# Routed experts: a table of all slots written once, gated rows from VectorE, x1 kept in the odd sums

## What was changed

Each selected assignment gets an entry (token, weight) in a table in DRAM, at the place of its slot: VectorE picks the weights and the places out of the one-hot of the selection (`picked`), and GpSimd writes the 8-byte entries with 48 indirect DMAs of 128 entries each, in between the work for the first blocks. After the fourth block the table is loaded into SBUF, and from then on token numbers and weights are read from it. The slots of blocks 0 to 6 are still found in the old way. The rows of the experts, and those of the shared expert, leave PSUM through VectorE, multiplied by `gate2` there. The odd sums start with x1 instead of zeros, so the end has one addition per tile, and no gate.

```diff
-        gate2 = at("gate2", RX + 16 * KIB, [P, D])
+        gate2 = at("gate2", RH, [P, D])
@@ sync
                 q.dma_start(h2_v[:, i], h2[:, i % 2]).then_inc(s_h2st[i % 2], 16)
+                q.dma_start(ffn_v[1][:, i], x1[:, i]).then_inc(s_xst, 16)
...
-            for i in range(NT + 1):
-                q.dma_start(ffn_d[1][i * P:(i + 1) * P, :], zrow[:]).then_inc(s_zst, 16)
+            q.wait_ge(s_xst, 16 * NT)
+            q.wait_ge(s_ssr, NT)
+            q.dma_start(gate2[:], modrow(5)).then_inc(s_bc, 16)
@@ scalar: shared rows and rows_out are taken away
-                    a.activation(shy[t % 2][:].rearrange("c (n f) -> c n f", n=2),
-                                 ps[:, 4 + 2 * (t % 2):6 + 2 * (t % 2), :], ACT.Copy).then_inc(s_sy, 1)
...
-                    reached(act, s_e2, i - 1)
-                    reached(act, s_sc[b], 16 * stored)
-                    rows_out(b)
@@ tensor
-                    reached(pe, s_slot, i + 2)
-                    find_slots(i + 2, b)
+                    if isinstance(i, int):
+                        pe.wait_ge(s_slot, i + 2)
+                        find_slots(i + 2, b)
@@ vector
+            def picked(of, out):
+
+                for h in range(2):
+                    t4 = slice(4 * h, 4 * h + 4)
+                    shape = [P, NT // 2, NE, TOP_K]
+                    step(tt(eqv[:], eq6[:, t4], bc(of[:, t4].unsqueeze(3), shape), ALU.mult))
+                    step(v.tensor_reduce(out[:, t4], eqv[:].rearrange("c i e k -> c i k e"), AX.X, ALU.add))
+
+            def r_entry_weights():
+                dve.wait_ge(s_rc, 3)
+                picked(rs1, ent_w[:, :, :, 1])
+
+            def r_entry_places():
+
+                a_, b_ = pos6[:, 0], pos6[:, 1]
+                picked(dest, a_.rearrange("c (i k) -> c i k", k=TOP_K))
+                step(ts(b_, a_, 1.0 / P, -(P - 1.0) / (2 * P), ALU.mult, ALU.add))
...
+                v.scalar_tensor_tensor(place[:], b_, 1.0 - P * TB, a_, ALU.mult, ALU.add).then_inc(s_ent, 1)
...
+            def shared_rows(t):
+                dve.wait_ge(s_m2, t + 1)
...
+                tt(shy[t % 2][:].rearrange("c (n f) -> c n f", n=2), ps[:, 4 + 2 * (t % 2):6 + 2 * (t % 2), :],
+                   gate2[:].rearrange("c (n f) -> c n f", n=2), ALU.mult).then_inc(s_sy, 1)
...
-                        3: [r_ranks, r_weights], 4: [r_blocks], 6: [first_slots], 7: [second_slots]}
+                        3: [r_ranks, r_weights], 4: [r_blocks, r_entry_places], 6: [first_slots], 7: [second_slots]}
...
+                if i >= 2:
+                    shared_rows(i - 2)
...
                     reached(dve, s_esl, i)
-                    hidden(1 - b)
+                    early = isinstance(i, int)
+                    if not early:
+                        dve.wait_ge(s_tabd, 16 * (2 + NT * TOP_K))
+                    hidden(i - 1, 1 - b)
                     turned_low(i, b)
-                    reached(dve, s_slot, i + 2)
-                    hold(i, b)
-                    slots(i + 2, b)
+                    if early:
+                        dve.wait_ge(s_slot, i + 2)
+                        hold(i, b)
+                        slots(i + 2, b)
+                        if i + 3 <= 6:
+                            onehot(i + 3, 1 - b)
+                    new_expert(dve, i + 1, weights_low)
                     if not (isinstance(i, int) and i == 1):
+                        reached(dve, s_e2, i - 1)
                         reached(dve, s_sc[b], 16 * stored)
-                        pick_rows(i - 2, b)
-                    onehot(i + 3, 1 - b)
-                    new_expert(dve, i + 1, weights_low)
+                        rows_out(b)
...
-            for i in range(NT):
-                f = ffn1[:, i]
-                dve.wait_ge(s_x[i], 48)
-                step(tt(f, f, gate2[:], ALU.mult))
-                step.run(tt(x1[:, i], x1[:, i], f, ALU.add))
-            step.settle()
...
-                    step(tt(f, f, gate2[:], ALU.mult))
-                    tt(x1[:, i], x1[:, i], f, ALU.add).then_inc(s_x2, 1)
+                    dve.wait_ge(s_x[i], 48)
+                    tt(f, f, ffn1[:, i], ALU.add).then_inc(s_x2, 1)
@@ gpsimd
+            p.dma_start(tab_d.rearrange("(p t) w -> p t w", t=TB), tab[:]).then_inc(s_tabd, 16)
...
+            def enter(n0, n1):
+
+                gp.wait_ge(s_tabd, 16 * (1 + n0))
+                for n in range(n0, n1):
+                    i, k = n // TOP_K, n % TOP_K
+                    p.indirect_dma_start(out=tab_d, in_=ent[:, i, k, :], in_offset=None,
+                                         out_offset=bass.IndirectOffsetOnAxis(ap=place[:, n:n + 1], axis=0))\
+                     .then_inc(s_tabd, 16)
...
+            enter(0, 6)
             gp.wait_ge(s_slot, 1)
             gather(0)
+            enter(6, 14)
             gp.wait_ge(s_slot, 2)
             gather(1)
+            enter(14, 18)
...
+                    if isinstance(i, int):
+                        gp.wait_ge(s_slot, i + 3)
+                        gp.wait_ge(s_xgt, i + 1)
+                        gather(b)
+                        if i > 1:
+                            gp.wait_ge(s_ey, i - 1)
+                            scatter(b, ids[:, i - 2:i - 1])
+                        enter(*TURNS[i - 1])
+                        continue
                     reached(gp, s_xgt, i + 1)
+                    row_of_table(i + 2, slot_id[b])
...
+                if isinstance(i, int) and i == 4:
+                    gp.wait_ge(s_tabd, 16 * (1 + NT * TOP_K))
+                    p.dma_start(tab[:], tab_d.rearrange("(p t) w -> p t w", t=TB)).then_inc(s_tabd, 16)
+                    gp.wait_ge(s_tabd, 16 * (2 + NT * TOP_K))
+
+            TURNS = ((18, 25), (25, 33), (33, 41), (41, 48))
```

More of the change, by code:

```diff
@@ L83, in layer_kernel @@
     ROWS = SEQ + P
+    TB = MAX_BLOCKS + 4
     PIECE = 256
@@ L218, in layer_kernel @@
         pre = at("pre", RX + 28 * KIB, [P, NT, NE])
+        ent = at("ent", RX + 23 * KIB, [P, NT, TOP_K, 2], I32)
+        ent_w = ent[:].bitcast(F32)
+        place = at("place", RX + 23.375 * KIB, [P, NT * TOP_K], I32)
+        pos6 = at("pos6", RX + 23.5625 * KIB, [P, 2, NT * TOP_K])
+        eqv = at("eqv", RW + 32 * KIB, [P, NT // 2, NE, TOP_K])
         off = [RC]
@@ L251, in layer_kernel @@
         slot_w = [small(f"slot_w{b}", 1) for b in range(2)]
-        ids = small("ids", MAX_BLOCKS + 4, I32)
+        ids = small("ids", 8, I32)
+        tab = small("tab", [TB, 2], I32)
+        tab_w = tab[:].bitcast(F32)
         held_w = [small(f"held_w{b}", 1) for b in range(2)]
@@ L269, in layer_kernel @@
         blk_d = nc.dram_tensor("blk_d", [P], I32).ap()
+        tab_d = nc.dram_tensor("tab_d", [P * TB, 2], I32).ap()
         x_v = x.rearrange("b (c i) d -> (b c) i d", i=NT)
@@ L371, in layer_kernel @@
         s_zst = sem("spare_rows_stored")
+        s_xst = sem("x1_stored")
         s_zr = sem("zero_rows")
@@ L389, in layer_kernel @@
         s_id = sem("slot_terms")
-        s_rid = sem("scatter_ids_ready")
+        s_ent = sem("table_entries_ready")
+        s_tabd = sem("slot_table_written_and_read")
         s_tick = sem("waits_taken")
@@ L406, in layer_kernel @@
         s_even = s_ada0
-        s_fbc = sem("final_rows_loaded")
         s_x2 = sem("x2_ready")
@@ L544, in _ @@
                 q.dma_start(h2_v[:, i], h2[:, i % 2]).then_inc(s_h2st[i % 2], 16)
+                q.dma_start(ffn_v[1][:, i], x1[:, i]).then_inc(s_xst, 16)
             q.wait_ge(s_zr, 1)
-            q.dma_start(ffn_d[0][SEQ:ROWS, :], zrow[:]).then_inc(s_zst, 16)
-            for i in range(NT + 1):
-                q.dma_start(ffn_d[1][i * P:(i + 1) * P, :], zrow[:]).then_inc(s_zst, 16)
+            for f in ffn_d:
+                q.dma_start(f[SEQ:ROWS, :], zrow[:]).then_inc(s_zst, 16)
+            q.wait_ge(s_xst, 16 * NT)
+            q.wait_ge(s_ssr, NT)
+            q.dma_start(gate2[:], modrow(5)).then_inc(s_bc, 16)
             q.wait_ge(s_op, NT)
@@ L594, in _ @@
             q.wait_ge(s_syst[1], 16 * 4)
-            q.dma_start(gfin[:], bcast(g_final, P)).then_inc(s_fbc, 16)
-            q.dma_start(gate2[:], modrow(5)).then_inc(s_fbc, 16)
+            q.dma_start(gfin[:], bcast(g_final, P)).then_inc(s_bc, 16)
             def blocks_up_to(e):
@@ L812, in weights_high, with store_shared @@
                      .then_inc(s_whi, 1)
+            def store_shared(t):
+                act.wait_ge(s_sy, t + 1)
+                act.dma_start(ffn_v[0][:, t], shy[t % 2][:]).then_inc(s_syst[t % 2], 16)
             for i in range(NT + 1):
@@ L822, in _ @@
                     a.activation(sil[i % 2][:], ps[:, i % 2, 0:FE], ACT.Silu).then_inc(s_sl, 1)
[L823 to L827, removed]
-                    a.activation(shy[t % 2][:].rearrange("c (n f) -> c n f", n=2),
-                                 ps[:, 4 + 2 * (t % 2):6 + 2 * (t % 2), :], ACT.Copy).then_inc(s_sy, 1)
-                    act.wait_ge(s_sy, t + 1)
```

(120 more changed lines are left out.)

## The program it belongs to

```python
x = x + gate1 * y                                   # x1 in the kernel
h2 = modulate(rms_norm(x, g_ffn), shift2, scale2)
scores = sigmoid(h2 @ w_router)                     # group-limited top 6 of 64
w_sel = w_sel / sum(w_sel) * 2.5
ffn = swiglu(h2, ws1, ws3, ws2)                     # the shared expert
for e in experts:                                   # rows of h2 that chose e
    ffn[tok] += swiglu(h2[tok], w1[e], w3[e], w2[e]) * wt
x = x + gate2 * ffn
return rms_norm(x, g_final)
```

## Baseline

| | before |
|---|---|
| median of 3 runs | 1588.2 us (1586.25 to 1589.53) |
| the profiled execution | 1589.55 us, span 1587.8 us |
| TensorE busy | 1470.7 us (93%) |
| VectorE busy | 956.1 us (60%) |
| ScalarE busy | 594.9 us (37%) |
| GpSimd busy | 424.1 us (27%) |
| 560 to 640 us, routing and shared expert | TensorE busy 75.98 of 80 us |
| 760 to 1480 us, expert blocks | TensorE busy 720.00 of 720 us, VectorE 522.46, GpSimd 272.22, DMA 0.91 |
| 1480 to 1588 us, last blocks and final norm | TensorE busy 37.65 of 108 us, VectorE 68.20 |

### Its profile

The page is one execution under the profiler, slowest core; times in us unless marked ns, Lnnn a source line. Parts: engine busy times, 40 slices in busy tenths (PEclk is TensorE's granted clock), DMA queues, the critical chain, the costliest instruction groups (busy, mean ns, idle before and its releaser), DMA issues.

```text
span 1587.8 us, 24910 instructions
## 1 busy us (share of the span) xinstructions
PE 1470.7 (93%) x5963; PEld 923.0 (58%) x5964; DVE 956.1 (60%) x1897; ACT 594.9 (37%) x887; POOL 424.1 (27%) x496
## 2 busy tenths in 40 slices
PE   5898999999999999899999999999999999999930
PEld 3465444445444444577777777777777777777610
DVE  5364466510243264777787787677667777688739
ACT  5101001021311211555565565455445555566512
POOL 0891000000000000133333333333333334334410
PEclk9898999999999999899999999999999999999965
DMA  8531333310430341789899899889878789899763
GB/s 305 162 91 65 120 120 118 135 40 0 161 124 40 134 184 63 282 289 359 266 340 362 273 371 323 259 279 307 291 238 301 248 307 339 270 360 365 250 204 153
DMA packets 115429, 353.11 MB, mean 222 GB/s; under 512 B 22905, under 2 KB 59706, under 8 KB 90178
## 3 DMA queue, kind: packets, MB, share of 16 engines
q1 hardware_dynamic: 89482, 279.30, 46.0%
q0 software_dynamic: 24192, 68.71, 19.2%
q10 hardware_dynamic: 1720, 4.67, 0.8%
HBM read 310.21 MB, written 61.36 MB: 234 GB/s over the span
## 4 chain that ended last, share of the span: by engine, by line
PE 86%; DVE 6%; DMA 3%; issue 2%; ACT 1%; SPq 1%; ACTq 0%; DVEq 0%; POOLq 0%; POOL 0%
PE ps L1233 18%; PE ps L1005 15%; PE ps L1219 9%; PE ps L1217 9%; PE ps L1218 9%; PE ps L1082 6%; PE ps L1205 5%; PE ps L1161 3%; PE ps L964 2%; PE ps L921 2%; PE ps L1182 1%; PE ps L1224 1%; PE ps L1142 1%; DMA w2t<-in_w 1%; PE ps L1132 1%
## 5 line engine op out<-in xcount | busy, mean ns | idle before, releaser
L1713 DVE TENSOR_TENSOR w_parts<-w_raw,w_parts (+1 forms) x256 | 296.5, 1220 | 47.0 <-ACT w_parts L810 39.0
L1233 PE MATMUL ps<-w2t,hidT 128*128 x664 | 307.9, 607 | 4.7 <-ACT hidT L852 4.7
L1217 PE MATMUL ps<-w_parts,xgh 128*128 (+1 forms) x664 | 294.6, 444 | 5.9 <-DVE xgl L1704 5.9
L810 ACT ACTIVATE w_parts<-w_raw (+1 forms) x256 | 249.7, 1046 | 57.0 <-issue 36.1
L1219 PE MATMUL ps<-w_parts,xgl 128*128 (+1 forms) x664 | 262.2, 395 | 0.0
L1218 PE MATMUL ps<-w_parts,xgh 128*128 (+1 forms) x664 | 259.9, 391 | 0.0
L1005 PE MATMUL ps<-hT,win 128*128 128x512 f32 x576 | 251.4, 593 | 1.5 <-ACT U L699 0.8
L1233 PEld LDWEIGHTS ps<-w2t,hidT 128*128 128x128 f32 x664 | 120.3, 191 | 125.9 <-issue 125.9
L1905 POOL TENSOR_TENSOR pwt<-pwt 128x1 f32<-128x1 f32 x165 | 58.7, 356 | 477.8 <-DVE slot_id L1656 335.3
L1005 PEld LDWEIGHTS ps<-hT,win 128*128 128x128 f32 x576 | 107.9, 190 | 132.2 <-issue 131.0
L1882 POOL DMA_INDIRECT ffn_d<-yo,row_id x83 | 176.1, 2122 | 20.7 <-issue 20.4
(11 more groups left out here) (323 smaller groups left out, 1501.1 us busy)
## 6 DMA issues: line engine op xcount, KB each, us to landing
w_raw<-in_w SPq DMA_DIRECT2D x128, 1024.0 KB, 10.1
w2t<-in_w SPq DMA_DIRECT2D x64, 1024.0 KB, 11.7
wada<-in_w_ada SPq DMA_DIRECT2D x16, 1024.0 KB, 5.4
win<-in_w_in SPq DMA_DIRECT2D x18, 512.0 KB, 6.4
ada<-in_w_ada SPq DMA_DIRECT2D x4, 2048.0 KB, 17.1
ffn_d<-zrow SPq DMA_DIRECT2D x10, 512.0 KB, 5.0
ffn<-ffn_d SPq DMA_DIRECT2D x10, 512.0 KB, 9.1
x_tok<-in_x SPq DMA_DIRECT2D x8, 512.0 KB, 6.5
```

What stands on the lines that cost most here:

```text
L810: a.activation(w_parts[:, bass.ds(high_of(e) + n * (W13 // 4), W13 // 4)], raw[:, bass.ds(low_of(e) - W_LO + n * (W13 // 4), W13 // 4)], A ...
L1217: t.matmul(ps[:, b, :], xgh[b][:, k, :], high[:, :, k, :], start=(k == 0), stop=False)
L1233: mm = t.matmul(ps[:, bank + n, :], hidT[b][:, k, :], w[:, bass.ds(third(e) * FK + k, 1), n * 512:(n + 1) * 512], start=(k == 0), stop=(k ...
L1713: tt(w_parts[:, bass.ds(low, W13 // 4)], raw[:, bass.ds(low - W_LO, W13 // 4)], w_parts[:, bass.ds(high_of(e) + n * (W13 // 4), W13 // 4)] ...
```

## Measured

Slower: a run takes 1.9% more time than it did.

The kernel became slower: 1617.4 us (median of 4 runs, 1616.3 to 1617.9) against 1587.2 us of the kernel before (median of 4), a ratio of 1.0189 with a 95% interval of 1.0171 to 1.0206. The profiled execution's span went from 1587.8 to 1614.5 us, by 26.7 us.

A forecast was written before the change was run, and what follows sets the result against it. It took TensorE to bound the expert blocks, about 10.35 us each, with loads able to follow. Sum: 1588.2 - 15 (slot search) - 19 (end) - 3 (ScalarE) + 13 (picks) + 16 (table wait) = 1580 us, range 1561 to 1605.

The forecast's parts named there:

- three named costs: Picks before the first block, 13 us; TensorE standing for the late table, 16 us; a lower clock after it, 2 to 3.
- three named gains: Slot search off TensorE, 15 us; shorter end, about 19 us; ScalarE free of the shared rows, some 3 us.
- the third gain: Before the first block: ScalarE, free of the shared rows, gives back some 3 us.
- the cost of the picks: Before the first block: eight VectorE passes of about 1.7 us, 14 us with small steps; 13 us counted after slack.
- The wait for the table: Early blocks: GpSimd's writes exceed 10.35 us per block, the table comes late for the fifth block, TensorE stands some 16 us.
- the prediction's strongest rival: Early blocks: a table write costs 2.1 us, GpSimd falls some 30 us further behind, 1608 us; only slower overall given, 0.25.
- The slot search: From about the seventh block its products leave TensorE: 0.20 us in each of 77 blocks, 15 us gained.
- keeps its slack: Expert blocks: VectorE loses about 2.6 us of slot work per block and gains one eviction near 1.3 us.
- The end: After the last block: two VectorE operations per tile are left, starting at an estimated 1544; about 19 us go.

## Looking back

### Why the prediction was wrong

It forecast 1580 us, a gain of 8 us, and gave the slower side a chance of one in four. The kernel became slower by 30 us, and the range up to 1605 us missed too. The three named costs and two of the three named gains were there, but mis-sized; the third gain, 3 us from a freed ScalarE, did not show, and one new wait was overlooked. The step that failed most is the cost of the picks. The picks are the eight long VectorE passes that take each selected assignment's weight and place out of the one-hot of the selection, and with the gain from ScalarE they were to delay the first block by 10 us; it came 22.0 us later.

**The main cause is what it takes to make the table.** With the table's 48 indirect writes left out, the same kernel took 1602.5 us instead of 1617.4; with the picks left out as well, 1581.4. So the picks cost 21 us and the writes 15: without them the wait before the sixth block shrank by 18.8 us, but later blocks, which in that run gather other rows, took 5.9 us longer. With the table alone, and the rows left on ScalarE, it took 1624.0 us against 1586.2 before. Even without writes and picks it was only 5 us faster than before, where the three gains of the forecast come to 37: the load of the table still delayed the sixth block by 5 us, and the blocks from 7 to 81, which gather other rows there too, gave only 1.0 us.

- *The picks, 13 us forecast, and 3 us given back by a ScalarE that no longer copies the shared expert's rows.* The prediction took each of the eight passes, of 1,536 elements, at 1.7 us, from 1.27 us for 1,024 (in proportion, 1.9). The multiplications took 1.76 us, but the reductions, which read one element in six, took 2.85. It also let a little slack absorb part of the first pick; instead TensorE waited 8.82 us behind the first and 12.06 behind the second, against 0 and 1.75 before, and the eight matmuls after each wait took 3.7 us more together at a lower clock. Together that is 8.82 + 12.06 - 1.75 + 3.7 = 22.8 us. The runs agree: from the shared expert's second product of its first tile, which stands ahead of the picks, to the first block it took 105.4 us with the picks, 82.2 with picks and writes left out, and 80.7 in the kernel before. So the picks cost 23.1 us there, and with the shared rows on VectorE instead of ScalarE nothing came back, but 1.6 us were added. The Trainium skill, page "SBUF — State Buffer", section "Door 1: The DMA port swizzle", says that an access which crosses to another line of 16 bytes pays a penalty; the trace agrees in direction (1,536 elements 24 bytes apart in 2.85 us, 3,072 neighbouring ones in 3.35 us), but the two reductions also differ in how many elements go into one result, and no run here changed the stride.
- *The wait for the table, 16 us forecast.* It made the step before the sixth block 23.2 us longer: TensorE stood 20.4 us for the table and, just before, 2.3 us for a block's rows, whose gather stood behind eight writes. Another 1.5 us came behind it at a lower clock; the prediction named 2 to 3 us for that, but its sum leaves them out. The write itself was priced well, 0.96 us where 1.05 or 1.59 was assumed, and not at 2.1 us, by which the prediction's strongest rival came to 1608 us. At 1.05 us seven writes, a gather and a scatter come to 10.0 us, which does not yet exceed a block's 10.35; GpSimd needed 15.4 us for such a block with eight writes. What was missing is the 0.30 us between two, the 2.3 us in which a batch waits for the one before it to land, and some 4 us for landing and loading the table. Without the writes 18.8 of the 23.2 us were gone. The Trainium skill, page "DMA: Bandwidth & Descriptors", section "SWDGE vs HWDGE vs iDMA", says that GpSimd computes such a DMA's descriptors in software before an engine moves a byte; the trace agrees in that the bytes hardly count: 128 entries of 8 bytes held GpSimd for 0.96 us, the gather of a block's rows of 4 KiB for 1.04.
- *The slot search, 15 us forecast for taking its small products off TensorE.* The price was nearly right: with the table alone the blocks took 10.17 instead of 10.34 us and gave 13.0 us, so the weights' loads could follow. In the change only 7.1 arrived. The failed step is that VectorE "keeps its slack". It has the slack in sum (busy 7.5 of 10.2 us in a block with a new expert), but the rows that it takes out of PSUM stand behind its passes over the next expert's weights, those wait for ScalarE (92.6 us in all, against 39.0 before) and it for the loads, and the next second product on TensorE waits for the rows. With the rows put ahead of the weights the long blocks were gone and the kernel took 1609.2 us, 8.1 us less, 6.0 of them in these blocks.
- *The end, 19 us forecast.* It became 17.2 us shorter, counted from the last block's start. That block itself started 3.0 us later relative to the one before it: the second product in between waited 3.90 us instead of 3.23, behind the last expert's weights, and took 6.25 us instead of 3.69 at a lower clock. The order of rows and weights is not the main reason, for with the rows ahead of the weights 2.0 of the 3.0 us stayed, and with the rows on ScalarE 2.8.

In spans the forecast was -8 us and the outcome +26.7, 35 us apart: 13 from the start (22.0 + 1.2 against 10), 9 from the wait for the table (24.7 against 16), 8 from the blocks (7.1 against 15), 5 from the end (14.2 against 19).

Three things stay open. Why the last blocks lengthen more when the table's writes are left out was not settled, since that kernel gathers other rows. What delays the last block was not settled either: no run changed the loads of the last weights. And an order in which the picks come after the routing's last copy for TensorE was not tried.

### What to carry to other kernels

A one-time preparation is priced on the path where it runs: 48 small writes and eight vector passes cost more at the start (15 and 21 us) than 75 blocks could give back at 0.175 us each (13 us). When work moves to an engine with slack, look at the instruction that will stand ahead of it and at what that instruction waits for: here swapping the two was worth 8.1 us. Parts of a change can need each other: the rows on VectorE without the table, with the slot work still there, cost 59 us.

### What the runs showed of the hardware

- An indirect write of 128 entries of 8 bytes held GpSimd nearly as long as the gather of a block's rows of 4 KiB: 0.96 against 1.04 us, plus 0.30 us to the next.
- A reduction over 1,536 elements that lie 24 bytes apart took 2.85 us, one over 3,072 neighbouring elements 3.35 us: 1.85 against 1.09 ns per element. The first adds up 64 elements to a result, the second 6.
- The same table load landed 2.28 us after its issue when the last scatter lay 12 us back, and, with the writes left out, 9.28 us after it when issued right behind the scatter of a block.
- In the stretch from 560 to 640 us, with waits of TensorE of 8.8 and 12.1 us in it, the mean granted clock was 0.87 instead of 1.00, and the eight matmuls behind the first wait took 5.84 instead of 3.60 us.
